# Layer 1's output stage: one square per block on ScalarE, six PSUM banks, residual loaded ahead

### Which function is being tuned?

```python
def rms_norm(x, g):
    xf = x.astype(jnp.float32)
    y = xf * lax.rsqrt(jnp.mean(xf * xf, axis=-1, keepdims=True) + NORM_EPS)
    return (y * g.astype(jnp.float32)).astype(x.dtype)

def stick_breaking_mixer(h, w_in, w_out):
    ...
    return (o.reshape(b, l, SB_WIDTH) * jax.nn.silu(g)) @ w_out

h = h + rms_norm(y, sb_post_norm[i])      # y: the mixer's output, 2048 x 1024 per core
return h[:, N_META:]
```

### What was edited?

The square of a block is one instruction over two adjacent banks (1024 columns). Its sum goes into `osum` directly, and ScalarE makes the inverse root by a logarithm and an exponential; GpSimd's three small operations per block go away. The banks go round by six. Each of the 16 blocks has a residual buffer of its own: four as before, and twelve in the place of `xnT1` and `w1b`, loaded once the last projection of layer 1 is made. The stores no longer stand between loads.

```diff
         hr1 = ([A.f32(D) for _ in range(4)]
+               + [v[:, 2 * D * i:2 * D * i + 2 * D].bitcast(F32) for v, n in
+                  [(xnT1.rearrange('p k n -> p (k n)'), 8)] + [(w.rearrange('p k n -> p (k n)'), 2) for w in w1b] for i in range(n)])
...
-            for b in range(1, NB + 4):
-                if b >= 5:
-                    sp_.wait_ge(s_hadd, 2 * NB + 2 * (b - 4))
-                    e.dma_start(out=out_d[(b - 5) * 128:(b - 4) * 128, :], in_=hr1[b % 4]).then_inc(d_out, 16)
-                if b < NB:
-                    if b >= 5:
-                        sp_.wait_ge(d_out, 16 * (b - 4))
-                    e.dma_start(out=hr1[b % 4], in_=hd[b * 128:(b + 1) * 128, :]).then_inc(d_hr[b % 4], 16)
+            for b in range(1, NB):
+                if b > 4:
+                    sp_.wait_ge(s_pj, NG * 8)
+                e.dma_start(out=hr1[b - 1], in_=hd[b * 128:(b + 1) * 128, :]).then_inc(d_hr[b - 1], 16)
+            for b in range(1, NB):
+                sp_.wait_ge(s_hadd, 2 * NB + 2 * b)
+                e.dma_start(out=out_d[(b - 1) * 128:b * 128, :], in_=hr1[b - 1]).then_inc(d_out, 16)
...
             for b in range(1, NB):
-                inverse_rms_out(NB + b - 1)
                 for half in range(2):
-                    po.wait_ge(d_hr[b % 4], 16 * ((b - 1) // 4 + 1))
+                    po.wait_ge(d_hr[b - 1], 16)
                     po.wait_ge(s_oe, 2 * (NB + b - 1) + half + 1)
-                    hs = hr1[b % 4][:, half * 512:(half + 1) * 512]
+                    hs = hr1[b - 1][:, half * 512:(half + 1) * 512]
                     e.tensor_tensor(out=hs, in0=hs, in1=ptmp1[half], op=ALU.add).then_inc(s_hadd, 1)
...
-                    if u >= 4:
-                        pe.wait_ge(s_oe, 2 * NB + u - 3)
+                    if u >= 6:
+                        pe.wait_ge(s_oe, 2 * NB + u - 5)
                     for c in range(8):
-                        m = e.matmul(out=bank(u % 4), lhsT=mixT1[:, c, (b - 1) * 128:b * 128],
+                        m = e.matmul(out=bank(u % 6), lhsT=mixT1[:, c, (b - 1) * 128:b * 128],
                                      rhs=wout1[:, c, half * 512:(half + 1) * 512], start=c == 0, stop=c == 7)
...
-            for b in range(1, NB):
-                for half in range(2):
-                    out_square(NB + b - 1, half, (2 * (b - 1) + half) % 4, junk1)
+            for n in range(NB, NB + 16):
+
+                u = 2 * (n - NB) % 6
+                ac.wait_ge(s_op, 2 * n + 2)
+                ac.wait_ge(*squared[-1])
+                squared.append((s_osq, n + NB + 1))
+                e.activation(out=junk1, in_=ps[:, 512 * u:512 * u + 1024], func=AF.Square, scale=1.0 / 32.0,
+                             accum_out=osum[:, n:n + 1]).then_inc(s_osq, 1)
+                ac.wait_ge(s_osq, n + NB + 1)
+                e.activation(out=ors[:, n:n + 1], in_=osum[:, n:n + 1], func=AF.Ln, bias=EPS).then_inc(s_ome, 1)
+                ac.wait_ge(s_ome, n + 1)
+                e.activation(out=ors[:, n:n + 1], in_=ors[:, n:n + 1], func=AF.Exp, scale=-0.5).then_inc(s_ors, 1)
...
-                scale_out(NB + b - 1, (u % 4, u % 4 + 1), ptmp1)
+                scale_out(NB + b - 1, (u % 6, u % 6 + 1), ptmp1)
```

More of the change, by code:

```diff
@@ L292, in build @@
         ss0, rs0, ss1, rs1 = A.f32(NB), A.f32(NB), A.f32(NB), A.f32(NB)
-        ostat = A.f32(2 * 33)
+        ostat = A.f32(2 * NB)
         osum = A.f32(33)
@@ L369, in build @@
         wout1 = A.bf16(8 * D).rearrange('p (k n) -> p k n', k=8)
-        hr1 = [A.f32(D) for _ in range(4)]
+        hr1 = ([A.f32(D) for _ in range(4)]
+               + [v[:, 2 * D * i:2 * D * i + 2 * D].bitcast(F32) for v, n in
+                  [(xnT1.rearrange('p k n -> p (k n)'), 8)] + [(w.rearrange('p k n -> p (k n)'), 2) for w in w1b] for i in range(n)])
         ptmp1 = [A.f32(512) for _ in range(2)]
@@ L386, in build @@
         d_x1l = [sem('d_x1l%d' % i) for i in range(3)]
-        d_hr = [sem('d_hr%d' % i) for i in range(4)]
+        d_hr = [sem('d_hr%d' % i) for i in range(16)]
         s_zx, s_zh, s_zk, s_zm, s_mh, s_esink, s_cw = (sem('s_zx'), sem('s_zh'), sem('s_zk'), sem('s_zm'), sem('s_mh'),
```

### What did one profiled run look like?

The page is one execution under the profiler, slowest core; times in us unless marked ns, Lnnn a source line. Parts: engine busy times, 40 slices in busy tenths (PEclk is TensorE's granted clock), DMA queues, the critical chain, the costliest instruction groups (busy, mean ns, idle before and its releaser), DMA issues.

```text
span 1389.5 us, 27228 instructions; the slowest of 8 cores (1378.1 to 1389.5 us)
## 1 busy us (share of the span) xinstructions
PE 1122.5 (81%) x8496; PEld 503.8 (36%) x8496; DVE 941.6 (68%) x1242; ACT 896.7 (65%) x1447; POOL 604.8 (44%) x604
## 2 busy tenths in 40 slices
PE   2676878887887766889988998899889998887875
PEld 1322333333444334334344343343433433422222
DVE  3781364445455235489999998999989989888422
ACT  2343355445454332598898988988889889899422
POOL 2000062043151322365565555655655555555476
PEclk9998999999999988799999999999999999988899
DMA  9932350161150661520020100200202000000056
GB/s 206 187 62 51 79 170 17 47 188 39 39 162 9 176 124 46 122 32 1 2 32 2 27 7 1 32 2 1 32 1 32 2 1 1 2 1 2 30 197 196
DMA packets 58234, 82.02 MB, mean 59 GB/s; under 512 B 15568, under 2 KB 44496, under 8 KB 58096
## 3 DMA queue, kind: packets, MB, share of 16 engines
q1 hardware_dynamic: 40640, 61.06, 15.0%
q0 software_dynamic: 17456, 19.24, 9.6%
HBM read 70.04 MB, written 20.45 MB: 65 GB/s over the span
## 4 chain that ended last, share of the span: by engine, by line
PE 35%; DVE 18%; ACT 16%; issue 15%; POOL 7%; SPq 4%; DMA 3%; ACTq 1%; DVEq 1%; POOLq 0%
PE ps L667 7%; DVE arena L1382 6%; PE ps L836 5%; PE ps L829 5%; ACT ps L1152 4%; SPq L462 4%; ACT arena L1137 3%; DVE arena L1238 3%; ACT arena L1146 3%; PE ps L923 3%; PE ps L935 2%; PE ps L912 2%; POOL arena L642 2%; PE ps L889 2%; PE ps L786 2%
## 5 line engine op out<-in xcount | busy, mean ns | idle before, releaser
L621 POOL TENSOR_TENSOR arena<-arena 128x512 f32<-128x512 f32 (+1 forms) x296 | 373.2, 1261 | 320.9 <-DVE arena L1372 244.3
L1382 DVE TENSOR_TENSOR arena<-arena,ps 128x1024 bf16<-128x1024 f32 (+1 forms) x296 | 355.6, 1201 | 15.7 <-ACT ps L1152 13.8
L1137 ACT ACTIVATE arena<-ps 128x1024 f32<-128x1024 f32 x288 | 292.4, 1015 | 0.9 <-PE ps L895 0.9
L1372 DVE SCALAR_TENSOR_TENSOR arena<-arena 128x512 f32<-128x512 f32 (+1 forms) x296 | 229.6, 776 | 43.1 <-ACT arena L1137 38.1
L1152 ACT ACTIVATE ps<-ps 128x512 f32<-128x512 f32 (+1 forms) x296 | 170.8, 577 | 81.0 <-PE ps L912 43.8
L836 PE MATMUL ps<-arena 128*128 128x512 bf16 (+1 forms) x832 | 203.3, 371 | 10.3 <-DMA arena<-w 8.5
L667 PE MATMUL ps<-arena 128*128 128x512 bf16 (+3 forms) x840 | 179.1, 364 | 34.2 <-ACT arena L1059 16.6
L1146 ACT ACTIVATE arena<-arena 128x512 bf16<-128x512 f32 x288 | 178.9, 621 | 0.2
L935 PE MATMUL ps<-arena 128*64 128x256 bf16 x1152 | 132.8, 291 | 27.0 <-DVE arena L1382 18.7
L912 PE MATMUL ps<-arena 128*128 128x512 bf16 x288 | 112.5, 391 | 22.8 <-ACT arena L1146 22.4
L1184 DVE SCALAR_TENSOR_TENSOR arena<-ps,arena 128x512 f32<-128x512 f32 x66 | 46.5, 747 | 121.8 <-POOL arena L549 121.8
(11 more groups left out here) (125 smaller groups left out, 1395.4 us busy)
## 6 DMA issues: line engine op xcount, KB each, us to landing
arena<-x SPq DMA_DIRECT2D x32, 512.0 KB, 6.2
arena<-w POOLq DMA_DIRECT2D x13, 1024.0 KB, 14.3
hd<-arena SPq DMA_DIRECT2D x17, 512.0 KB, 3.0
arena<-hd SPq DMA_DIRECT2D x16, 512.0 KB, 4.3
out<-arena SPq DMA_DIRECT2D x16, 512.0 KB, 4.4
arena<-arena SPq DMA_DIRECT2D x32, 135.0 KB, 3.1
arena<-wout POOLq DMA_DIRECT2D x2, 2048.0 KB, 26.6
x1d<-arena SPq DMA_DIRECT2D x12, 256.0 KB, 2.9
```

The costliest lines, as they stand in the source:

```text
L621: e.tensor_tensor(out=sx[g % 2][0:p, :, 0:w], in0=e_sb[g % 4][0:p, :, 0, 0:w], in1=e_sb[g % 4][0:p, :, 1, 0:w], op=ALU.add).then_inc(s_s, 1)
L1137: e.activation(out=e_sb[g % 4], in_=zs.rearrange('p (s r q) -> p s r q', s=2, r=2), func=AF.Exp).then_inc(s_e, 1)
L1372: e.scalar_tensor_tensor(out=eb[0:p, :, 1, 0:w], in0=eb[0:p, :, 0, 0:w], scalar=1.0, in1=eb[0:p, :, 1, 0:w], op0=ALU.add, op1=ALU.mult).th ...
L1382: e.tensor_tensor(out=out, in0=e_sb[g % 4][0:p, :, :, 0:w], in1=X.unsqueeze(2).to_broadcast([p, 2, 2, w]), op=ALU.mult).then_inc(s_a, 1)
```

### What were the times without the change?

| | before |
|---|---|
| time, median of 3 runs | 1390.09 us (1388.83 to 1391.13) |
| the profiled execution's own time | 1391.11 us |
| its span (slowest core, core 2) | 1389.5 us |
| spans of the eight cores | 1378.1 to 1389.5 us |
| PE / DVE / ACT / POOL busy, of the span | 81% / 68% / 65% / 44% |
| first matmul of the output stage | at 1302.50 us |
| PE / DVE / ACT / POOL busy from 1340 to 1350 us | 7.23 / 3.20 / 3.14 / 6.87 us |
| granted TensorE clock from 1310 to 1370 us | 1.00 |
| granted TensorE clock from 1302.5 to 1312 us | 0.73 |
| bytes moved from 1340 to 1350 us | 178 GB/s, 0.59 of the DMA engines' time |

### Did it help?

Run time went down by 1.3%.

Three runs of the changed kernel took 1369.83, 1370.33 and 1375.82 us; the ratio to the kernel before is 0.9873, with a 95% interval of 0.9841 to 0.9905. The profiled execution took 1369.83 us, with a span of 1368.2 us on core 0, 21.3 us less than before.

A forecast was written before the change was run, and what follows sets the result against it. Only the last 87 us change, bound by TensorE's matmuls at 3.46 us a block instead of a 4.81 us ring: 1302.5 + 55.3 + 2.7 + 7.8 = 1368.3 us of span; predicted time 1369 us, range 1363 to 1379.

The forecast's parts named there:

- the new step: Output stage, per block: TensorE runs without a wait, 3.61 us for 16 matmuls less overlap, about 3.46 us.
- The 55.3 us for the stage: Output stage: 16 blocks at about 3.46 us each, TensorE running without a wait.
- its slow beginning: Output stage's first 32 matmuls: 9.59 us at a lowered clock, 2.7 us over the steady rate, kept.
- The end: After the last matmul: 3.5 us root and eviction, one addition of 1.25 us, some 3 us store; 7.8 us.
- The loads in the last head pair: Twelve loads of 0.5 MB moved where queues are nearly idle; should cost at most a few us.
- The ring, "root, eviction, matmuls, square": Old output stage: every engine waits in this cycle, 4.81 us a block; VectorE waits 3.40 us, TensorE 1.19 us.
- the banks as part of the cure: Output stage: TensorE gets three blocks of banks instead of two; its old wait for banks was 1.19 us.
- it stands between two pairs of additions: GpSimd's root in the old output stage; GpSimd fullest engine but one, its additions alone 2.48 us a block.
- takes the loads out of the stage: Output stage: the change removes the twelve residual loads of 0.5 MB; no gain was priced for it.
- The rival, a denser stream of matmuls granted half the clock for the whole stage,: Output stage: 256 matmuls take 110 us, time about 1422 us; no own chance, slower by over 0.2% 0.03.
- The stretch of layer 0: Earlier part of the kernel, granted clock 0.50, cited as precedent for half the clock through the output stage.

### Why was the prediction right, and where its reasoning was not?

The time came out as forecast, 1369.8 to 1375.8 us against 1369 us, because the new step of a block was right. The mechanism given for the old step was wrong, and a second limit of about the same size was missed.

**The main cause.** Before, a block of the output stage cost 4.81 us, set by a ring of GpSimd and VectorE: GpSimd's additions of one block, its root of the next, VectorE's first eviction, the additions again. A second ring ran beside it in the DMA queue, each load waiting for a store to land, at 5.4 to 5.8 us a round, hidden by a lead of four blocks. Both had to go. With the root alone on ScalarE the kernel took 1389.3 us, with more banks and the early loads but the root on GpSimd 1389.7 us; before it took 1390 us. With root and loads together, on four banks as before, it took 1370.8 us, and TensorE's 3.45 us for 16 matmuls became the step.

**The new step** was forecast as 3.46 us from 16 matmuls in 3.61 us less the overlap; measured 3.45 us. The 55.3 us for the stage, with 2.7 us for its slow beginning, make 58.0; measured 57.2 from the first matmul's start to the last one's end. The 0.8 us lie in the beginning: the granted clock was again at the lower level, 1.2 GHz (0.51 of full speed), but for 4.2 us instead of 5.1 (weight loads 0.43 us apart, then 0.22). TensorE had been busy 6.8 of 10 us at the end of the last head pair.

**The end** was forecast as 3.5 us of root and eviction, 1.25 us for an addition and 3 us for the store, 7.8 us; it took 8.4 us. The mis-sized term is the addition. Only one was counted behind the last eviction, but two of 1.25 us follow one another from the end of the block's first eviction on, so the last one ends 2.0 us after the last eviction (1365.19 against 1363.21 us). That the forecast span of 1368.3 us met 1368.2 to 0.1 us is luck: 0.8 us too much at the beginning and 0.6 us too little at the end cancelled.

**The loads in the last head pair** were allowed a few us. They cost none that shows: the stage began at 1302.61 us instead of 1302.50, although 0.98 of the DMA engines' time was used for 10 us.

**The ring, "root, eviction, matmuls, square", was the failed step.** The trace of before had the answer: ScalarE's sum was ready 2.8 us before the root began, so neither matmuls nor squares were on the path. With the root left on GpSimd, a third pair of banks left every wait as it was (3.40 and 1.2 us), and with the root on ScalarE four banks did as well as six. The prediction counted the banks as part of the cure; they are none. It came to the right number because it computed the new step from TensorE's own time, which holds for either ring.

**Whether the root had to leave GpSimd** was not asked; the prediction only saw that it stands between two pairs of additions. What cost was that position, much more than the work. The same three operations put ahead of the previous block's additions brought the step to 3.79 us and the kernel to 1375.2 us, 15 of the 20 us.

**The loads were treated as a side matter.** The prediction "takes the loads out of the stage" and gave it no price. Left in, waiting for stores, they would have eaten the whole gain, as the run with the root alone shows: its last load was issued at 1376.85 us, 0.6 us after that of the kernel before. The sign was on the queue's rows, 5.4 to 5.8 us from store to store where the engines took 4.81.

**The rival, a denser stream of matmuls granted half the clock for the whole stage,** did not come: on all eight cores the granted clock from 1320 to 1350 us was 1.00, with TensorE busy 29.4 to 30.0 of the 30 us. The stretch of layer 0 that it rested on did not bear on it either: there the clock was 0.50 with TensorE busy only 6.06 of 10 us, a thinner stream and not a denser one.

**ScalarE's table.** Square, logarithm and exponential ran in 1.02, 0.20 and 0.20 us with no table load among ScalarE's instructions of the stage. For the last two the Trainium skill says why in "ScalarE: Activation LUTs", section "Table sets: the hidden batching unit": one set holds both the logarithm and the exponential, so going from one to the other needs no new load. The trace agrees.

### What carries over to other kernels?

Before pricing a new step, name the old ring by checking for each member when its input was ready: an engine whose result lay ready for 2.8 us is not in it, however long it waits elsewhere. Then look for the second limit of the same size, above all in a DMA queue with a round longer than the step that only a head start hides; while that limit stayed here, removing the first brought nothing (1389.3 us against 1390). And where an in-order engine has a short operation that others wait for behind a long one that nobody waits for, try the order of the two before moving work to another engine.

### What did the runs show of the hardware?

- In the kernel with the root alone on ScalarE, rounds of store, landing, load and the next store moved 1 MB in 5.6 us (about 190 GB/s) with 0.59 to 0.67 of the DMA engines' time in use. The same traffic, with a buffer for each load and so without the wait, ran at 299 to 310 GB/s. A 512 KB store landed in a median of 2.7 us alone, 3.8 us beside loads issued behind it, and 5.2 us when it was issued right behind a load in the same queue. The Trainium skill ("DMA: Bandwidth & Descriptors", section "Anatomy of one DMA — SWDGE (gpsimd) path") puts most of a transfer's fixed cost, on the path of transfers issued by GpSimd, down to waiting until the write is confirmed, most of all in HBM. The transfers here are issued by SyncE: their runs show that a wait for the landing costs much, but not how it splits into moving and confirming.
- On the slowest core TensorE ran through 57.2 us of matmuls on 512 columns in one piece, with a granted clock of 1.00 from 1310 us to their end. From 1320 to 1350 us all eight cores of the chip did the same, busy 29.4 to 30.0 of 30 us at a granted clock of 1.00.
- A root of a 128 x 1 column by the power operation took GpSimd 0.57 us, three times the 0.20 us of each of ScalarE's two steps.
